# Sample state updates of a decoder trunk with the mask on the values, two samples a matmul, and the attended values' squares moved behind the next head's first scores

### What does this kernel compute?

```python
def hgrn_chunk(S, q, logf, kk, v):            # a sample is one chunk of 4 tokens
    b = jnp.cumsum(logf, axis=2)
    ...
    b_last = b[:, :, -1:, :]
    S_new = jnp.exp(b_last[:, :, 0, :])[..., None] * S + jnp.einsum('bhsk,bhsv->bhkv', kk * jnp.exp(b_last - b), v)
    return S_new, o

def mixer_out(o_attn, o_rec, subln, lam_init, w_out):
    oa = (rms_norm(o_attn, subln) * (1.0 - lam_init)).reshape(B, T, ATTN_WIDTH)
    return jnp.concatenate([oa, o_rec.astype(oa.dtype)], axis=-1) @ w_out
```

### Which lines change?

The mask that keeps a sample's rows moves from the keys to the values. `spread_keys` writes masked copies of the values (`RIM`): for samples 0 to 3 at partitions 0 to 31, for samples 4 to 7 at partitions 32 to 63, by two multiplications; a copy puts the keys at partitions 32 to 63 too (`KD2`). A matmul of the sample updates then holds the keys as weights and streams the masked values of two samples (256 columns): four matmuls a head in place of eight, the first half of them on rows 0 to 31, the second on rows 32 to 63. Apart from that, for the first three heads `attention_squares(h)` goes from the end of `recurrence(h)` to behind `scores(h + 1, 0)`; for the last head it stays.

```diff
--- before.py
+++ after.py
@@ -282,7 +282,8 @@
         A, At = [part(21984, T), part(24032, T)], [part(23008, T), part(25056, T)]
         X = [part(19424 + j * TT, TT) for j in range(4)]
         AT = tiles(24032, NT)
-        KDM = tiles(25056, NB)[0:NS]
+        RIM = room[0:2 * NS, 25056:25056 + 4 * P].rearrange("p (s c) -> p s c", c=P)
+        KD2 = room[NS:2 * NS, 25568:25568 + P]
         x = [part(X_AT[t], D) for t in range(NT + 1)]
         rb0 = part(RB_AT, TT)
         hf = part(HF_AT, TT).rearrange("p (s w) -> p s w", s=NPC)
@@ -784,8 +785,8 @@
                     for half in range(2):
                         u = SU_USE + half
                         bank = bank_free(h, u)
-                        for j in range(4):
-                            last = mm(bank[:, j * P:(j + 1) * P], KDM[:, 4 * half + j, :], RI[0:NS, NT, :], start=True, stop=True)
+                        for j in range(0, 4, 2):
+                            last = mm(bank[:, j * P:(j + 2) * P], KD2 if half else KDT[0:NS, NT, :], RIM[NS * half:NS * half + NS, j:j + 2, :], start=True, stop=True)
                         last.then_inc(rec_ready[u % 2], 1)
 
                 def outputs(h):
@@ -882,6 +883,8 @@
                     if h == 0:
                         unit(h, F_POS, 0)
                     scores(h, 0)
+                    if h:
+                        attention_squares(h - 1)
                     v_part("v0", 0, 4), v_part("v1", 4, 8)
                     if h:
                         outputs(h - 1)
@@ -963,7 +966,6 @@
                     level(h, 7)
                     sample_updates(h)
                     turn_half(h)
-                    attention_squares(h)
 
                 def last_recurrence(h):
                     turn(h, 7)
@@ -1586,8 +1588,10 @@
 
                 def spread_keys(h):
                     dve.wait_ge(tb_ready, tb_use(h, "p7"))
-                    v.tensor_tensor(KDM, KDT[0:NS, NT:NT + 1, :].broadcast_to([NS, NB, P]),
-                                    keep["rowmask"][:, :].rearrange("p (b o) -> p b o", o=1).broadcast_to([NS, NB, P]), ALU.mult).then_inc(kdm_ready, 1)
+                    for half in range(2):
+                        mask = keep["rowmask"][:, 4 * half:4 * half + 4].rearrange("p (b o) -> p b o", o=1).broadcast_to([NS, 4, P])
+                        v.tensor_tensor(RIM[NS * half:NS * half + NS], RI[0:NS, NT:NT + 1, :].broadcast_to([NS, 4, P]), mask, ALU.mult)
+                    v.tensor_copy(KD2, KDT[0:NS, NT, :]).then_inc(kdm_ready, 1)
 
                 def state_updates(h):
                     if h:
```

### What does the profiler show before the change?

One profiled execution on the slowest core, in us unless ns is written; L12 is line 12 of the kernel. 1 busy time (PEld: TensorE's weight loads), 2 busy tenths in 40 slices (PEclk: granted clock), 3 DMA queues, 4 the chain that ended last, 5 costly groups with the idle time before them and its releaser, 6 DMA issues.

```text
span 1439.5 us, 27690 instructions
## 1 busy us (share of the span) xinstructions
PE 1383.7 (96%) x10238; PEld 1309.6 (91%) x10238; DVE 1015.1 (71%) x1738; ACT 713.3 (50%) x1412; POOL 636.1 (44%) x416
## 2 busy tenths in 40 slices
PE   6999999999999998899989999999999999999998
PEld 5888999799889887669989999999999999999998
DVE  6448555855496557856598877778878777896952
ACT  6537554755564555354464444443444444444452
POOL 0000300030004002222149999999999975464840
PEclk9999999999999999999998999999999999999999
DMA  9221113110311032745411344334323448976862
GB/s 288 94 74 31 30 32 104 30 45 17 105 45 31 25 97 66 233 145 178 120 51 48 116 133 133 128 109 133 100 82 114 133 148 283 334 209 205 251 197 75
DMA packets 175126, 171.61 MB, mean 119 GB/s; under 512 B 9399, under 2 KB 145084, under 8 KB 175036
## 3 DMA queue, kind: packets, MB, share of 16 engines
q1 hardware_dynamic: 173790, 169.61, 37.4%
q10 hardware_dynamic: 1246, 0.79, 0.2%
HBM read 125.98 MB, written 44.39 MB: 118 GB/s over the span
## 4 chain that ended last, share of the span: by engine, by line
PE 47%; DVE 5%; DMA 2%; issue 1%; SPq 0%; ACT 0%; ACTq 0%; DVEq 0%
PE f_up L2389 8%; PE f_up L2391 8%; PE f_up L2390 8%; PE f_gp L2391 6%; PE f_gp L2389 6%; PE f_gp L2390 6%; DMA f_stage<-a_d 1%; PE f_dn L2389 1%; PE f_dn L2390 1%; PE f_dn L2391 1%; DMA f_ksum<-w_down 0%; DVE f_act L2991 0%; DMA a_d<-f_u 0%; DVE f_t2f L2870 0%; DVE f_t L2887 0%
## 5 line engine op out<-in xcount | busy, mean ns | idle before, releaser
L143 PE MATMUL z_ps<-h_hi,w_hi 128*128 128x352 f32 x600 | 203.0, 338 | 0.0
L145 PE MATMUL z_ps<-h_hi,w_lo 128*128 128x352 f32 x600 | 195.2, 325 | 0.0
L144 PE MATMUL z_ps<-h_lo,w_hi 128*128 128x352 f32 x600 | 194.8, 325 | 0.0
L2356 POOL TENSOR_TENSOR f_qlo<-f_raw,f_qhi 128x512 fp32r<-128x512 f32 x88 | 158.1, 1806 | 40.4 <-ACT f_qhi L2650 23.0
L2360 POOL TENSOR_TENSOR f_bring<-f_braw,f_bring 128x512 fp32r<-128x512 f32 x77 | 111.5, 1455 | 97.9 <-ACT f_bring L2681 97.7
L601 POOL TENSOR_TENSOR room<-room 128x1056 f32<-128x1056 f32 x4 | 9.7, 2436 | 311.7 <-ACT room L1269 311.7
L2356 POOL TENSOR_TENSOR f_qlo<-f_sum,f_qhi 128x512 fp32r<-128x512 f32 x66 | 120.9, 1845 | 13.0 <-ACT f_qhi L2650 13.0
L2991 DVE TENSOR_TENSOR f_act<-f_stage,f_act 128x264 fp32r<-128x264 f32 x132 | 94.7, 739 | 40.6 <-ACT f_act L2694 40.6
L143 PEld LDWEIGHTS z_ps<-h_hi,w_hi 128*128 128x128 f32 x600 | 114.7, 191 | 1.8 <-issue 1.3
L144 PEld LDWEIGHTS z_ps<-h_lo,w_hi 128*128 128x128 f32 x600 | 115.2, 192 | 0.3
L145 PEld LDWEIGHTS z_ps<-h_hi,w_lo 128*128 128x128 f32 x600 | 114.6, 191 | 0.0
(11 more groups left out here) (470 smaller groups left out, 5007.0 us busy)
## 6 DMA issues: line engine op xcount, KB each, us to landing
f_stage<-a_d SPq DMA_DIRECT2D x132, 132.0 KB, 3.1
w_raw<-w_in SPq DMA_DIRECT2D x28, 512.0 KB, 3.9
a_d<-f_u SPq DMA_DIRECT2D x11, 1056.0 KB, 9.1
f_raw<-w_gate SPq DMA_DIRECT2D x22, 512.0 KB, 5.8
f_raw<-w_up SPq DMA_DIRECT2D x22, 512.0 KB, 5.0
f_braw<-w_down SPq DMA_DIRECT2D x44, 256.0 KB, 3.8
f_ksum<-w_down SPq DMA_DIRECT2D x33, 256.0 KB, 3.2
s_d<-f_ksum SPq DMA_DIRECT2D x11, 768.0 KB
```

What stands on the lines that cost most here:

```text
L143: nc.tensor.matmul(out, whi[:, k, :], hi[:, k, :], start=(k == 0), stop=False)
L144: nc.tensor.matmul(out, whi[:, k, :], lo[:, k, :], start=False, stop=False)
L145: last = nc.tensor.matmul(out, wlo[:, k, :], hi[:, k, :], start=False, stop=(k == chunks - 1))
L2356: tt(qlo[i][:, :, :], source(b, i), qhi[i][:, :, :].bitcast(F32), ALU.subtract).then_inc(aw_ready, 1)
```

### What were the times without the change?

| | |
|---|---|
| time, median of 3 runs | 1441.3 us (1438.89 to 1441.97) |
| profiled execution, its own time | 1441.33 us |
| span of the profile | 1439.5 us |
| TensorE matmuls (PE) busy | 1383.7 us, 96% of the span |
| TensorE weight loads (PEld) busy | 1309.6 us, 91% |
| VectorE (DVE) busy | 1015.1 us, 71% |
| ScalarE (ACT) busy | 713.3 us, 50% |
| GpSimd (POOL) busy | 636.1 us, 44% |
| mean granted TensorE clock | 0.986 of full speed |

### What was predicted before the run?

TensorE was taken to bound the stretch between one head's recurrence and the next head's attention. Terms of -1.2, +0.6 and +0.3 us were summed to -0.3 us; the forecast was 1440.8 us, range 1437.8 to 1443.0.

### Did it help?

The kernel needs nearly the same time, 0.19% more.

The kernel became slower by a fifth of a per cent: 1444.03 us (median of 12 runs, 1439.04 to 1445.83) against 1441.85 us of the kernel before (median of 12 runs); the ratio is 1.0019, 95% interval 1.0010 to 1.0028, that is +1.4 to +4.0 us. The forecast was 1440.8 us with a range up to 1443.0.

What follows compares the result with a forecast made beforehand.

Steps and rivals of the forecast that it cites:

- The first saving: Sample updates on TensorE: 1.8 us in place of 2.09, 0.3 us saved in each of four heads, -1.2 us.
- The wait at the outputs: Output matmuls wait for ScalarE's later logarithms, giving back most of the gain in three of four heads: +0.6 us.
- the 0.2 us between the end of the first logarithm and the outputs: Before the output matmuls: the first logarithm, half of 1.26 us, had been done for only 0.2 us.
- VectorE, 0.2 us once or twice: Masking takes 1.7 us in place of 1.50, delaying work like that the fourth level waited 1.0 us for: +0.3 us.
- The strongest way to the other side: Sample updates' row halves partly side by side, no waits at outputs: 0.9 us gained a head, 1437.7 us; faster 0.11.

### Why was the prediction wrong?

The main cause of the slowdown is the reorder, that is, the squares moved behind the next head's first scores. ScalarE can take the logarithm of the attended values' sums only when TensorE has done the squares, needs a table load of 1.28 us first, and the recurrence's output matmuls wait until its first logarithm has freed their bank. Before the change this chain ended just in time: the outputs started 0.87 us after the start of the logarithms without a wait, and with the change, where TensorE is shown waiting, still 0.83 us after it, so only 0.04 us was to spare. The change put the next head's first scores, 0.42 us, ahead of the squares; the logarithm came 0.50 us later, TensorE stood 0.48 us at the outputs, and these started 6.34 us after the sample updates instead of 5.88. This was read in two heads; in the third the clock was at 1.2 GHz at that place. Taken for all three it is 3 x 0.46 = 1.4 us. With the squares moved and the updates left as they were, the interval was 6.36 us and the time 0.12% longer (interval 0.02 to 0.23%); with the new updates and the squares left in place, it was 5.85 us in two of three heads and the time the same (0.9995, up to 1.0005); with the whole change and the table loaded while ScalarE was idle, it was 5.69 us in all three heads and the time that of the kernel before (0.9999). With 0.4 us from VectorE in the last head the sum is 1.8 us, inside the measured 1.4 to 4.0; that all of this 0.4 us reaches the end is not shown.

- **The first saving, 0.3 us in each of four heads by wider matmuls: this step failed.** The prediction put the updates at 1.8 us in place of 2.09. It compared 2.09 us with 2.06 us for a group that streams as many columns, although both lengths hold waits, and no row showed the 1.8. Both forms stream the same 2048 columns, and these set the time: 0.111 us an instruction of 128 columns before (16 of them: 1.78 us), 0.215 us one of 256 after (8: 1.72). From the updates to the next work of TensorE it was 2.02 us and is 1.99: 0.03 saved in three heads. The second half, moreover, goes into the bank that VectorE's copies of the seventh level hold: it starts 0.94 us after the first, and its weight load is shown waiting 0.21 us for them. Had the updates shrunk by 0.3, the squares would have come 0.20 us later and not 0.47.
- **The wait at the outputs, +0.6 us: the mechanism was right, its size was off, for two reasons.** The prediction named the chain over ScalarE's logarithms, and its 2.48 us from the squares to the logarithm held (2.50). It put the squares 0.1 to 0.15 us later, where they came 0.47 us later, because the saving was not there. And it counted on the 0.2 us between the end of the first logarithm and the outputs as room; the outputs followed hardly closer when they did wait, and 0.04 us was to spare. So the 0.50 us became a loss of 0.46 us a head.
- **VectorE, 0.2 us once or twice: wrong in size and place.** The two multiplications and the copy take 0.4 us more than the one multiplication (1.83 against 1.42). The fourth level's wait of 1.0 us did not grow; in the first three heads VectorE has the time (from the masked values to the sample updates TensorE's list of waits names none for it in these heads). In the last head, where VectorE is the busiest engine, its work comes 0.4 us later for the next 10 us, as the rows below show for its start (from the start of the masking to the next work of VectorE 593.08 - 591.94 = 1.14 us before, 597.94 - 596.40 = 1.54 after). Behind that, stretches at 1.2 GHz lie differently in the profiles, and how much of the 0.4 us reaches the end cannot be read.
- **The strongest way to the other side, two row halves side by side:** they do run side by side, but only where nothing holds the second half. In the last head both banks are free, and the updates take TensorE 1.07 us instead of 1.98. Even there nothing is won: the squares wait for the first four of VectorE's eight updates (2.15 us in all) and start 2.50 us after the sample updates, against 2.53.
- **The sum and the range:** the terms add up to -0.3 us, which from 1441.3 gives 1441.0; the forecast of 1440.8 is 0.2 lower than its own sum. The range was set about that net. With the saving struck out and nothing counted as room at the outputs, the same sum would have given about +1.4 + 0.3 and a centre near 1443.

Last head, timeline of the kernel before: VectorE's masked keys and next work, TensorE's sample updates and next work.

```profile
591.94 1.21 DVE L1589 TENSOR_TENSOR room<-room,rowmask 32x1024 f32<-32x1024 f32 x1
593.08 3.01 DVE L1600 SCALAR_TENSOR_TENSOR room<-room,ends,S 128x128 f32<-128x128 f32 x8
...
618.58 2.05 PE L788 MATMUL S<-room 32*128 32x128 f32 x16
...
620.56 0.66 PE L751 MATMUL TA<-ident,room 128*128 128x128 f32 x4
```

The same of the kernel after; in the last rows the squares wait for VectorE.

```profile
596.40 1.37 DVE L1593 TENSOR_TENSOR room<-room,rowmask 32x512 f32<-32x512 f32 x2
597.70 0.21 DVE L1594 COPY room<-room 32x128 f32<-32x128 f32 x1
597.94 3.03 DVE L1604 SCALAR_TENSOR_TENSOR room<-room,ends,S 128x128 f32<-128x128 f32 x8
...
624.39 1.14 PE L789 MATMUL S<-room 32*128 32x256 f32 x8
...
625.46 0.66 PE L752 MATMUL TA<-ident,room 128*128 128x128 f32 x4
625.63 2.15 DVE L1617 SCALAR_TENSOR_TENSOR room<-room,ends,S 128x128 f32<-128x128 f32 x8
...
626.89 1.10 PE L810 MATMUL S<-room,ones 128*128 128x512 f32 x2 [0.78 <-DVE room L1617]
```

That the rest of the measured +2.2 us (medians) beyond 1.8 belongs to the change is not shown; it lies within the interval. Part of it may be the clock: its mean was 0.9848 in the 12 runs of the whole change and 0.9857 in the 31 runs of the kernel before that stand beside the other four kernels; by 0.67 us for each 0.001, an estimate fitted through those 73 runs, that is 0.6 us. With the new updates alone the clock was higher (0.9875), which may have hidden a cost: at an equal clock that fit leaves +0.9 us for them (about 0 to 1.9), and +1.6 us (0.7 to 2.5) for the squares moved alone.

### What carries over to other kernels?

On a busy in-order engine, what goes first is what starts the longest chain over other engines: where that chain ends with nothing to spare, work put ahead of it costs its full length, here 0.42 us of scores for outputs that start 0.46 us later. A short distance between a releasing instruction's end and the next start is not room by itself: compare it with the same distance where a wait is shown (here 0.87 and 0.83 us from the logarithms' start). Before merging matmuls, count the streamed columns: here they stayed the same, and 16 instructions of 1.78 us in all became 8 of 1.72; read the time of one instruction, not the length of a group with waits in it. Where a chain holds a table load on ScalarE, look for idle time ahead of it: one activation of one column, issued there, took the 1.28 us off the chain.

### What did the runs show of the hardware?

- Matmuls of 32 rows on rows 0 to 31 and on rows 32 to 63 run side by side when both halves' banks are free: in the last head 8 instructions of 256 columns start in four pairs, 0.01 us apart in a pair, and take 1.07 us to TensorE's next work; where the second half waited for its bank and started 0.94 us after the first, 1.99. The Trainium skill, "TensorE: Matmul & The Clock Gate", section "Part 3: Packing small matmuls — row/col tiling", says that matmuls in different row groups overlap; this case's trace agrees, and adds that a wait in program order ahead of the second group takes the overlap away.
- Taking the table load out of the chain brought the logarithm 1.28 us nearer to the squares (2.50 to 1.22), exactly the load's own length. The Trainium skill, "ScalarE: Activation LUTs", section "What ACT_TABLE_LOAD costs", gives about 1283 ns for the load and about 1380 ns for a drain with it; the trace agrees with the first, and shows no drain where ScalarE was idle before: the load, started early, ran from 209.10 us for 1.28 us, and the activation behind it started at 210.40. Nor does one show where ScalarE had just worked: in the kernel before, the load ahead of the norm's exponential starts at 213.88 us, 0.02 us after the end of the logarithms, and takes 1.28 us.
- In all three kernels with the new updates (the whole change, the new updates alone, and the whole change with the table early), VectorE's first update of head 0 started 1.59 us after the sample updates, 0.36 us later than in heads 1 and 2 (1.23). Why head 0 differs was not found.
